# Layer one's input projection taken tile by tile with five weight pieces, the last feed-forward groups by weight part, the last norm in five stretches

### What does this kernel compute?

```python
def layer(x, l, cond, rope, ctx_k, ctx_v):
    sh1, sc1, g1, sh2, sc2, g2 = ada_modulation(cond, w_ada[l], b_ada[l])
    h = rms_norm(x, norm1_g[l]) * (1.0 + sc1) + sh1
    p_pool, p_q, p_k, p_v, p_uv = jnp.split(h @ w_in[l], SPLITS, axis=-1)
    y_a = ...   # multi-scale pooling of p_pool, small matmul, scale
    y_b = ...   # differential attention over cached and new k, v
    u, v = jnp.split(jax.nn.gelu(p_uv), 2, axis=-1)
    y_c = ...   # u * (spatial mix of layer_norm(v) + b)
    x = x + g1 * (jnp.concatenate([y_a, y_b, y_c], axis=-1) @ w_out[l])
    h2 = rms_norm(x, norm2_g[l]) * (1.0 + sc2) + sh2
    gate, up = jnp.split(h2 @ w_ffn_in[l], 2, axis=-1)
    x = x + g2 * ((jax.nn.silu(gate) * up) @ w_ffn_out[l])
    return x, k_cat, v
# two layers, then
y = rms_norm(x, final_g)      # for context and latent tokens
```

### Which lines change?

In layer one each tile now takes pieces 8, 0, 5, 6 and 7 in turn. Piece 7 has a home of its own (the place where the queries go later), is issued when half of tile 1's input has landed, and is no longer in the ring. Most constants are loaded later, and VectorE waits for the gate's gain alone before tile 0's gating norm. The order of ScalarE and VectorE in both layers follows. At the end of layer one's feed-forward, the last four groups are computed together, one weight part after the other. The final norm has five stretches, one of 512 tokens and four of 256, and GpSimd scales half of the blocks in the first four.

```diff
         for i in W_IN_ORDER:
-            piece(("in", l, i), w_in[l, i])
+            if (l, i) != (0, 7):
+                piece(("in", l, i), w_in[l, i])
...
-    STRETCH = ((0, 512), (512, 1024), (1024, 1280), (1280, 1536))
+    STRETCH = ((0, 512), (512, 768), (768, 1024), (1024, 1280), (1280, 1536))
+    stretch_tile = lambda s: STRETCH[s][0] // 512
     NF = ("nf",)
-    NF_BANK = (6, 7, 5, 4)
+    NF_BANK = (6, 7, 5, 4, 6)
...
+    W7 = aview(A_QT, 4096, BF16).rearrange("p (k n) -> p k n", k=8)
...
-            e.wait_ge(*ring_in[slot_of[pk]].at(pk))
+            own_home = pk == ("in", 0, 7)
+            if own_home:
+                e.wait_ge(*u_in.at("u"))
+            else:
+                e.wait_ge(*ring_in[slot_of[pk]].at(pk))
+            weights = W7 if own_home else ring(pk)
             bk = next_bank()
             for w in psum.take(key, bk):
                 e.wait_ge(*w)
             for k in range(8):
                 e.wait_ge(*hy(key[1], 1, k, t))
-                ins = e.matmul(PS[:, bk, :], ring(pk)[:, k, col0:col0 + 128], HY[:, k, tile(t)], start=(k == 0), stop=(k == 7))
+                ins = e.matmul(PS[:, bk, :], weights[:, k, col0:col0 + 128], HY[:, k, tile(t)], start=(k == 0), stop=(k == 7))
             ins.then_inc(*psum.fill(key))
...
-                    if l == 0 and t == 1:
-                        for m in range(4 * half, 4 * half + 4):
-                            stat(("n1", 0), m, 2)
                     group(("p1", l, 0, half, t), ("in", l, 0), half * 128, t)
+                if l == 0 and t == 1:
+                    for m in range(4):
+                        stat(("n1", 0), m, 2)
                 for cc in range(4):
                     v_mm(l, t * 4 + cc)
-                    if l == 0 and t == 0 and cc in (0, 1):
-                        for m in range(4 * cc, 4 * cc + 4):
+                    if l == 0 and t < 2 and cc == 1:
+                        for m in (range(4), range(4, 8))[t]:
+                            stat(("n1", 0), m, t + 1)
+                if l == 0:
+                    if t == 0:
+                        for m in range(4, 8):
                             stat(("n1", 0), m, 1)
-            for j in range(2):
-                for t in range(NT):
-                    group(("u", l, j, t), ("in", l, 7), j * 128, t)
+                    for j in range(2):
+                        group(("u", 0, j, t), ("in", 0, 7), j * 128, t)
+            if l == 1:
+                for j in range(2):
+                    for t in range(NT):
+                        group(("u", 1, j, t), ("in", 1, 7), j * 128, t)
...
-                for (m, t) in FO_LAST:
-                    bk = next_bank()
-                    for w in psum.take(("fo", l, m, t), bk):
-                        e.wait_ge(*w)
+                for some in (FO_LAST[0:1], FO_LAST[1:2], FO_LAST[2:]):
+                    banks = [next_bank() for _ in some]
+                    for (m, t), bk in zip(some, banks):
+                        for w in psum.take(("fo", l, m, t), bk):
+                            e.wait_ge(*w)
                     for part, (kb, nk) in enumerate(FO_PARTS):
                         pk = ("fo", l, 3, part)
                         e.wait_ge(*ring_in[slot_of[pk]].at(pk))
-                        for k in range(nk):
-                            ins = e.matmul(PS[:, bk, :], ring(pk)[:, k, m % 2 * 128:m % 2 * 128 + 128],
-                                           ACTB[:, kb + k, tile(t)], start=(kb + k == 0), stop=(kb + k == NFF - 1))
-                        if part < 2 and (m, t) == FO_LAST[-1]:
+                        for (m, t), bk in zip(some, banks):
+                            for k in range(nk):
+                                ins = e.matmul(PS[:, bk, :], ring(pk)[:, k, m % 2 * 128:m % 2 * 128 + 128],
+                                               ACTB[:, kb + k, tile(t)], start=(kb + k == 0), stop=(kb + k == NFF - 1))
+                            if part == 2:
+                                ins.then_inc(*psum.fill(("fo", l, m, t)))
+                                piece_end[pk] = ("fo", l, m, t)
+                        if len(some) > 1 and part < 2:
                             ins.then_inc(*pe_piece.up(pk))
-                        if part == 1 and m == 6 and t > 0:
-                            stat_ffn(t - 1, 14 + 2 * t)
-                    ins.then_inc(*psum.fill(("fo", l, m, t)))
-                    piece_end[pk] = ("fo", l, m, t)
+                        if len(some) > 1 and part == 0:
+                            stat_ffn(0, 16)
+                stat_ffn(1, 18)
...
+        sgv_gelu(0, 0)
+        ev_pool(0, 0, 0)
+        ev_pool(0, 1, 0)
+        sgv_root(0, 0)
         for m in range(4):
             sq(("n1", 0), m, 1)
+        stage_out(0, ("v", 0, 0))
+        stage_out(1, ("v", 0, 1))
+        for m in range(4, 8):
+            sq(("n1", 0), m, 1)
+        stage_out(0, ("v", 0, 2))
+        root(("n1", 0), 1)
+        affine(0, 1, A1, 0, 1, range(4))
+        stage_out(1, ("v", 0, 3))
+        affine(0, 1, A1, 0, 1, range(4, 8))
+        for j in range(2):
+            ev_u(0, j, 0)
+        for m in range(4):
+            sq(("n1", 0), m, 2)
+        sgv_gelu(0, 1)
+        ev_pool(0, 0, 1)
+        ev_pool(0, 1, 1)
+        for m in range(4, 8):
+            sq(("n1", 0), m, 2)
+        sgv_root(0, 1)
...
+            if l == 1:
+                root(("n1", 1), 1)
+                affine(1, 1, A1, 0, 1, range(8))
+                root(("n1", 1), 2)
                 for t in range(NT):
-                    key = ("u", l, j, t)
-                    e.wait_ge(*psum.full(key))
-                    e.activation(out=UT[:, j, tile(t)], in_=PS[:, psum.bank(key), :], func=AF.Gelu_apprx_tanh).then_inc(*psum.empty(key))
+                    for half in range(2):
+                        ev_pool(1, half, t)
+                    sgv_gelu(1, t)
+                    if t == 0:
+                        stage_out(0, ("v", 1, 0))
+                        stage_out(1, ("v", 1, 1))
+                        affine(1, 1, A1, 0, 2, range(3))
+                        stage_out(0, ("v", 1, 2))
+                        sgv_root(1, 0)
+                        affine(1, 1, A1, 0, 2, range(3, 5))
+                        stage_out(1, ("v", 1, 3))
+                        affine(1, 1, A1, 0, 2, range(5, 8))
+                    else:
+                        sgv_root(1, t)
...
-                for (m, t) in FO_LAST[:3]:
+                for (m, t) in FO_LAST[:2]:
                     sq(tag, m, t)
                 root(tag, 0)
                 e.wait_ge(*dve_mod.at((1, "A1", 1)))
-                affine(1, 1, A1, 0, 0, range(4))
-                sq(tag, *FO_LAST[3])
-                affine(1, 1, A1, 0, 0, range(4, 8))
-                sq(tag, *FO_LAST[4])
-                root(tag, 1)
-                affine(1, 1, A1, 0, 1, range(4))
-                sq(tag, *FO_LAST[5])
-                affine(1, 1, A1, 0, 1, range(4, 8))
-
-        for s in range(4):
+                affine(1, 1, A1, 0, 0, range(8))
+                for (m, t) in FO_LAST[2:]:
+                    sq(tag, m, t)
+
+        for s in range(len(STRETCH)):
             for m in (6, 7):
-                sq(NF, m, s)
                 if s > 0 and m == 6:
                     root_last(s - 1)
-        root_last(3)
+                sq(NF, m, s)
+        root_last(4)
...
-        def scaled(s):
+        def scaled(s, halves=(0, 1)):
 
             lo, hi = STRETCH[s]
             e.wait_ge(*act_rstd.at((NF, s)))
             e.wait_ge(*dve_acc.at(("gained", 7, s)))
-            for half in range(2):
+            for half in halves:
                 ks = slice(4 * half, 4 * half + 4)
                 e.tensor_tensor(out=xs(ks, lo, hi), in0=xs(ks, lo, hi), in1=rstd(NF, s).unsqueeze(1).to_broadcast([128, 4, hi - lo]),
                                 op=ALU.mult).then_inc(*dve_y.up((s, half)))
...
+        sgv_stats(0, 0)
+        ev_v(0, 0)
+        ev_v(0, 1)
+        e.wait_ge(*const_gn.at("gn"))
+        sgv_normed(0, 0)
+        ev_v(0, 2)
+        norm(0, 1, 1, range(4))
+        ev_v(0, 3)
+        norm(0, 1, 1, range(4, 8))
+        sgv_stats(0, 1)
+        for c in range(4, 7):
+            ev_v(0, c)
+        norm(0, 1, 2, range(8))
+        ev_v(0, 7)
+        sgv_normed(0, 1)
+        sgv_stats(0, 2)
+        for c in range(8, 10):
+            ev_v(0, c)
+        sgv_normed(0, 2)
+        for c in range(10, 12):
+            ev_v(0, c)
         e.wait_ge(*const_sp.at("all"))
+        lam_sums()
...
-                    if n in (2, 4):
-                        norm(1, 1, n // 2 - 1, range(4))
-                    if n in (3, 5):
-                        norm(1, 1, (n - 3) // 2, range(4, 8))
+                    if n == 1:
+                        norm(1, 1, 0, range(8))
+                norm(1, 1, 1, range(8))
...
-                scaled(s - 1)
-        scaled(3)
+                scaled(s - 1, (0,))
+        scaled(4)
...
```

(136 more changed lines are left out.)

### What does the profiler show before the change?

The page is one execution under the profiler, slowest core; times in us unless marked ns, Lnnn a source line. Parts: engine busy times, 40 slices in busy tenths (PEclk is TensorE's granted clock), DMA queues, the critical chain, the costliest instruction groups (busy, mean ns, idle before and its releaser), DMA issues.

```text
span 1317.3 us, 22173 instructions; the slowest of 8 cores (1312.6 to 1317.3 us)
## 1 busy us (share of the span) xinstructions
PE 1211.8 (92%) x7370; PEld 604.6 (46%) x7370; DVE 548.5 (42%) x983; ACT 547.1 (42%) x790; POOL 129.1 (10%) x199
## 2 busy tenths in 40 slices
PE   2669989999999999999998998999999999999995
PEld 1334445654444444444444444655444444444443
DVE  1156857656411121113254784765631111121346
ACT  2464689965511111111165558996651111111112
POOL 2000420000010000000010152000000000000000
PEclk9789999999999999999998998999999999999998
DMA  9934233541265443223322423353214232323215
GB/s 178 228 85 89 57 65 66 85 77 23 43 99 94 80 76 53 49 44 57 60 43 55 97 50 65 66 98 65 38 27 82 47 65 35 62 44 60 45 29 192
DMA packets 32841, 94.60 MB, mean 72 GB/s; under 512 B 5472, under 2 KB 8928, under 8 KB 31968
## 3 DMA queue, kind: packets, MB, share of 16 engines
q0 software_dynamic: 24336, 75.41, 34.6%
q1 hardware_dynamic: 8400, 17.78, 3.8%
HBM read 158.09 MB, written 10.49 MB: 128 GB/s over the span
## 4 chain that ended last, share of the span: by engine, by line
PE 77%; ACT 7%; DMA 6%; DVE 5%; issue 4%; DVEq 0%; ACTq 0%; SPq 0%; POOL 0%; POOLq 0%
PE PS L808 28%; PE PS L835 10%; PE PS L791 6%; PE PS L768 6%; PE PS L526 5%; PE PS L638 5%; ACT ARENA L1034 4%; PE PS L845 4%; DMA RING<-w_in 3%; PE PS L622 3%; PE PS L542 2%; DMA RING<-w_ada 2%; PE PS L858 2%; PE PS L876 1%; DMA EDGE<-c_edge 1%
## 5 line engine op out<-in xcount | busy, mean ns | idle before, releaser
L808 PE MATMUL PS<-HY,RING 128*128 128x512 bf16 x1728 | 374.6, 379 | 1.2 <-DVE ARENA L1457 1.2
L808 PEld LDWEIGHTS PS<-HY,RING 128*128 128x128 bf16 x1728 | 168.7, 98 | 204.3 <-issue 2.5
L1457 DVE TENSOR_TENSOR ARENA<-PS,XB 128x512 bf16<-128x512 f32 x132 | 84.5, 685 | 329.2 <-PE PS L808 271.5
L1044 ACT ACTIVATE XB<-PS 128x512 bf16<-128x512 f32 x132 | 70.8, 598 | 356.3 <-PE PS L808 315.8
L1034 ACT ACTIVATE ARENA<-PS,NBA 128x1024 bf16<-128x1024 f32 x176 | 186.5, 1115 | 15.7 <-PE PS L623 15.1
L912 ACT ACTIVATE SQ<-X 128x512 bf16<-128x512 f32 (+1 forms) x116 | 70.2, 620 | 222.8 <-DVE X L1450 174.1
L526 PE MATMUL PS<-HY,RING 128*128 128x512 bf16 x576 | 134.3, 382 | 5.6 <-ACT ARENA L1108 2.1
L1450 DVE SCALAR_TENSOR_TENSOR X<-PS,MOD,X 128x512 f32<-128x512 f32 x90 | 67.5, 750 | 169.9 <-PE PS L845 128.3
L835 PE MATMUL PS<-ARENA,RING 128*128 128x512 bf16 x576 | 126.3, 379 | 1.9 <-DVE ARENA L1457 1.4
L638 PE MATMUL PS<-ARENA 128*128 128x129 bf16 x1408 | 110.1, 224 | 0.3 <-ACT ARENA L1034 0.3
L638 PEld LDWEIGHTS PS<-ARENA 128*128 128x128 bf16 x1408 | 82.3, 99 | 36.2 <-issue 33.8
(11 more groups left out here) (163 smaller groups left out, 1184.3 us busy)
## 6 DMA issues: line engine op xcount, KB each, us to landing
RING<-w_ffn_in POOLq DMA_DIRECT2D x44, 512.0 KB, 6.1
RING<-w_ada POOLq DMA_DIRECT2D x36, 512.0 KB, 7.2
RING<-w_in POOLq DMA_DIRECT2D x18, 512.0 KB, 7.0
RING<-w_ffn_out POOLq DMA_DIRECT2D x16, 512.0 KB, 5.7
X<-xin SPq DMA_DIRECT2D x6, 1024.0 KB, 12.4
RING<-w_out POOLq DMA_DIRECT2D x8, 512.0 KB, 7.7
yout<-X SPq DMA_DIRECT2D x4, 1024.0 KB, 4.5
ARENA<-w_ada POOLq DMA_DIRECT2D x6, 512.0 KB, 26.3
```

Of the source, the lines that this page charges most:

```text
L808: ins = e.matmul(PS[:, base + t, :], slot[:, k, jj * 128:jj * 128 + 128], HY[:, k, tile(t)], start=(k == 0), stop=(k == 7))
L1044: e.activation(out=XB[:, b, :], in_=PS[:, psum.bank(key), :], func=AF.Silu).then_inc(*psum.empty(key))
L1457: e.tensor_tensor(out=ACTB[:, j, tile(t)], in0=PS[:, psum.bank(key), :], in1=XB[:, len(ffn_done) % 3, :], op=ALU.mult).then_inc(*psum.empt ...
```

### How long did it take before?

| | |
|---|---|
| median of 3 runs | 1318.68 us (1318.3 to 1319.69) |
| profiled execution, own time | 1318.83 us |
| its span, slowest core | 1317.3 us (cores 1312.6 to 1317.3) |
| TensorE matmul busy | 1211.8 us, 92% |
| VectorE, ScalarE, GpSimd busy | 548.5, 547.1, 129.1 us |
| granted TensorE clock, cores | 0.977 to 0.984 |
| TensorE busy, 40 to 60 us and 60 to 80 us | 14.57 and 11.46 of 20 us, clock 0.76 and 0.75 |
| chain of work that ended last | TensorE 77%, ScalarE 7%, DMA 6%, VectorE 5% |

### What did the forecast say?

The prediction took TensorE, 92% busy, to bound the kernel and counted its idle time: 1318.7 - 10 (first phase) - 3.5 (seam) - 2.5 (end) = 1302.7, stated as 1303 us, range 1296 to 1312.

### Did it help?

New time over old: 0.9869, so faster.

The changed kernel took 1301.97 us (median of 4 runs, 1299.72 to 1303.13), against 1318.49 us for the kernel before in the same comparison (1317.73 to 1319.69). The ratio is 0.9869, 95% interval 0.9857 to 0.9881: 1.3% faster, 16.5 us by the medians. The profiled execution was the fastest of the four (1299.72 us, span 1298.0 us on its slowest core), so differences of spans come out a little larger than 16.5 us.

What follows compares the result with a forecast made beforehand.

Steps and rivals of the forecast that it cites:

- layer one's first phase: Between 20 and 125 us TensorE waits for normalized tiles, w_in and a bank; of 16 us of waits, 10 us expected back.
- the seam between the layers: Between the layers TensorE waits 4.4 us for w_in; earlier release of its slot was expected to give 3.5 us.
- the end: Last norm and tail: narrower stretches with half the scaling on GpSimd, less their costs, were expected to give 2.5 us.
- the largest of the phase: First phase: TensorE's longest wait, 8.5 us, comes because VectorE waits for all constants before it touches tile 1.
- 3.5 us of TensorE work that fills the time of tile 1's norm: First phase: tile 0's two u groups, 3.5 us, give TensorE work while tile 1 is normalized.
- a few us of wait before tile 2: First phase: a few us of TensorE wait were left before tile 2, as ScalarE has as much work as TensorE.
- ScalarE's work at 21 us a tile: First phase: ScalarE gets about 21 us of work per tile, estimated from its instruction lengths, as much as TensorE.
- the 2.1 us wait ahead of the gate's spatial-mix matmuls: First phase: TensorE waits 2.1 us for a bank that ScalarE empties, counted in the 16 us of waits.
- 56 matmuls before the last group ends in place of 14: Seam: by weight part, the slot for the awaited w_in comes free 56 matmuls ahead, about 12 us, not 14 matmuls.
- narrower stretches, with half of the scaling on GpSimd: End: these take most of the scaling delay away, costing about 1 us in matmuls and a statistic, plus GpSimd's slower multiply.
- TensorE's 2.0 us wait for statistics: End: one 512-wide VectorE scaling takes 4.48 us and holds TensorE's statistics 2.0 us; most of this was to go.

### Why the prediction held, and where its steps did not

The forecast was 1303 us in a range of 1296 to 1312, and the time is 1301.97 us. Its sum was 10 us for layer one's first phase, 3.5 us for the seam between the layers, 2.5 us for the end. Cut at the same matmuls, the profiled runs give 13.0, 4.0 and 1.8 us. The total came out nearer than its terms: the first was put 3 us too small, the last 0.7 us too large (the three measured ones sum to 18.8 us and not 16.5, as the profiled run was the fastest of the four).

**Main cause: layer one's first phase.** With this phase of the change alone the kernel took 1308.1 us in place of 1321.1 us on the same chip, 13.0 us less. More than half of it is one wait: VectorE stood idle 28.3 us until the last of the constants had landed at 71.1 us, and tile 1's norm, which needs none of them, stood behind it in VectorE's order; TensorE then waited 8.5 us. With that wait taken away from in front of the norm, each constant waited for where it is first needed and the one that comes first, the gate's gain, transferred earlier, the kernel took 1313.8 us (ratio 0.9946, 7.1 us), and TensorE's wait fell to 1.25 us. The forecast named this wait as the largest of the phase, which holds.

**The u groups between the tiles.** The forecast counted 3.5 us of TensorE work that fills the time of tile 1's norm, the groups of the gate's u. With these groups put back behind the third tile the stretch up to layer one's last feed-forward groups grew by 3.2 us, and TensorE waited 3.53, 1.20 and 0.72 us for normalized blocks in place of 0.61, 1.87 and 0 (the slowest core of each). What is left of the phase, about 3 of the 13 us, was not run by itself (taking the long wait away shortened the same stretch by 6.6 us); the wait for w_in, 3.7 to 5.0 us on all cores before, is 1.4 us at most after, and is not there at all on four cores.

**The first phase was mis-sized: 10 us said, 13 us measured.** Two terms were off. The forecast left a few us of wait before tile 2, as it put ScalarE's work at 21 us a tile, as long as TensorE's; ScalarE was busy 45.0 us over the three tiles, 15 us a tile, and TensorE did not wait there at all. And it counted waits only. Up to the gate's spatial-mix matmuls TensorE's idle time on core 7 fell by 11.2 us (17.5 to 6.3) and its busy time by another 3.7 us for the same matmuls, as the granted clock went from 0.87 to 0.94: behind the waits it had run at the lower of its two levels, 1.2 GHz and not 2.4. The page "TensorE: Matmul & The Clock Gate" of the Trainium skill (section "What's actually happening") puts it so: "the default state is throttled, and activity releases the throttle." The traces agree, with 6.33 us for the 32 matmuls of the gate's v behind the 8.5 us wait against 3.66 us for the next tile's.

**A wait that was counted and did not go.** The forecast counted the 2.1 us wait ahead of the gate's spatial-mix matmuls among those that might go. It came back behind them, 2.11 us for a bank that VectorE has yet to empty, because VectorE does the pooling passes first. On four cores the eight matmuls behind it took 3.3 to 3.5 us in place of 1.89; on the other four further short waits follow. So a difference read at the spatial-mix matmuls overstates the phase: on core 7 it is 14.9 us there (82.9 to 68.0), and 10.7 us at layer one's last feed-forward groups (611.0 to 600.3, the least of the eight cores). The 4.2 us between are on this core three waits for VectorE, 2.11, 0.65 and 1.26 us, which the kernel before does not have there.

**The seam: the size held, the cause only in part.** The forecast said 3.5 us, because the slot of the weights that TensorE waits for comes free 56 matmuls before the last group ends in place of 14. The wait for w_in, 2.9 to 4.4 us on all cores before, did vanish, and the stretch is 4.0 us shorter. But the piece that is waited for is the last of three, and its slot comes free when the last group ends, before and after; only the two pieces ahead of it go out earlier. And with their slots given free late again the kernel took 1300.8 us, no slower than the changed one at 1301.3 us on that chip, with a wait of at most 1.5 us. So the early release is not needed for the gain. Two things shorten the wait. The new order (the last four feed-forward groups computed together, one weight part after the other, and the norm work on ScalarE and VectorE rearranged to it) brings TensorE to the value groups 10.0 us after the last piece's issue and not 7.4 us (medians of the cores). The early slots let the last piece land 6.3 us after its issue and not 10.4 us. With the new order in place the second saves only the remaining 0.7 us of wait, and TensorE then runs a later group in 4.38 us in place of 3.66. Part of the time that the new order brings is no gain in itself, as TensorE waits 1.2 us for statistics and runs the first gate's-v group in 4.27 us in place of 3.66. What does pay is that the long wait goes: the 32 matmuls behind it took 9.68 us on the slowest core, those behind the short one 7.07 us. Which part of the new order does this (the groups by weight part, or the orders of ScalarE and VectorE) was not taken apart, and the early slots were not tried under the old order.

**The end: the size nearly, its place not.** The forecast expected that narrower stretches, with half of the scaling on GpSimd, take away most of TensorE's 2.0 us wait for statistics. They did not: it waits 2.2 us there, and the last groups take 32.2 us against 32.0. The whole gain is in the tail, 11.7 us against 13.7 in the median of the cores. There TensorE waits 1.43 us for the last statistics in place of 3.67 us: VectorE takes up the last group 0.4 us after TensorE's last matmul starts (1286.71 less 1286.3), where before it was still scaling for 1.6 us (1305.15 less 1303.6), and three halves remain to be scaled in place of four (3.70 us against 4.62). What held the first part back is that the two engines slow each other. A 512-wide half took VectorE 3.35 us beside GpSimd, where it took 2.28 us alone; VectorE's 256-wide gain multiply took 0.77 us on average and not 0.35; and GpSimd's 256-wide multiply took 0.72 us at best and 2.77 us at worst. The page "SBUF — State Buffer" of the Trainium skill (section "SBUF: two separate sides") tells of a port pair that VectorE and GpSimd share by an exclusive lock, one blocked for the other's whole instruction. These rows agree with it: GpSimd's 2.77 us multiply starts 1.2 us into VectorE's 3.35 us scaling and ends 0.6 us behind it, and such a multiply takes 0.72 us by itself.

### What carries over to other kernels?

A wait for a group of constants should stand at the first operation that reads them and name only those: here one such wait, in front of work that needed none of them, was worth 7 of 16.5 us. When a change removes waits of TensorE, count the matmuls behind them at the lower clock too, and look whether a wait comes back behind the point at which you measure. Where a transfer is late, ask which piece is waited for, when it is issued, when it is wanted, and which others are under way with it: a change can shorten that wait without issuing the piece any earlier.

### What was not expected of the hardware?

VectorE and GpSimd scaling at the same time slowed each other so much that sharing the work freed VectorE of little. In the stretch of the last groups, VectorE's busy time rose from 20.5 to 24.2 us (core 7) although GpSimd had taken half of the scaling over, and GpSimd spent 15.4 us. A part of the rise is the finer cut, 36 instructions in place of 31.

TensorE's clock fell without a long wait too. In the second layer of the changed kernel the gate's-v group of the second tile took 4.38 us for matmuls that take 3.66 us for the third, on all eight cores, with TensorE not waiting ahead of either; the last wait of 1 us stood 16 us earlier. And a short wait in between went with a faster group: with the slots given free late, the five cores that waited 0.6 to 1.5 us for w_in took 3.66 to 3.73 us for this group, and the three that did not took 4.38 us.

The last of three 512 KB pieces landed 10.4 us after its issue (median of the cores) with the other two issued 1 and 3 us ahead of it, and 6.3 us after it with them issued 5 and 12.5 us ahead.
